# The triangular inverses of a delta-rule stage, divided by rows between VectorE and GpSimd

## What was changed

Both solves are divided by rows of the inverse. VectorE computes rows 0 to 5 of every column (`SHARED = 6`). GpSimd computes rows 6 and up for columns 6 to 30, with a scratch tile `part_pool` of its own: for the first solve all columns at once, once the blocks are in, ahead of its page loads; for the second, seven columns behind each of the loads of page groups 8 to 11. The two engines don't wait for each other within a solve, since a row of the inverse needs only itself and the block. The turn and the store of the inverse wait for both.

```diff
@@ -1299,6 +1299,7 @@
         page_steps += [("p_apply", x - 1)]
 
     EARLY = GROUP + 2
+    SHARED = 6
     STEPS = [("decay", ORDER[0])]
 
     def score_steps(i):
@@ -1386,6 +1387,7 @@
         eg, dec_t = eg_dec_t[:, 0], eg_dec_t[:, 1]
         blk, x = (st.sb(s, [P, NGROUP, BLK, BLK]) for s in ("blk", "x"))
         part = st.sb("part", [P, HALF // 4 * HALF // 4])
+        part_pool = st.sb("part_pool", [P, HALF // 4 * HALF // 4])
         s_blk, s_x = (st.sb(s, [H, TS, TS]) for s in ("s_blk", "s_x"))
         y = mat("y", 3)
         y_s = st.sb("y_s", [P, H, P])
@@ -1420,6 +1422,7 @@
         zeros_set = st.sem("zeros_set")
         block_stored, s_block_stored = [st.sem(f"block_stored{n}") for n in range(NGROUP)], st.sem("s_block_stored")
         block_in, s_block_in = [st.sem(f"block_in{n}") for n in range(NGROUP)], st.sem("s_block_in")
+        low_done = [st.sem(f"low_done{n}") for n in range(NGROUP)]
         solve_done, solve_done_1, s_solve_done, turned_done = st.sem("solve_done"), st.sem("solve_done_1"), st.sem("s_solve_done"), st.sem("turned_done")
         solve_stored, s_solve_stored = [st.sem(f"solve_stored{n}") for n in range(NGROUP)], st.sem("s_solve_stored")
         y_in, y_s_in = [st.sem(f"y_in{b}") for b in range(3)], st.sem("y_s_in")
@@ -1494,6 +1497,7 @@
 
             def store_solved(n):
                 sp.wait_ge((solve_done, solve_done_1)[n], 1)
+                sp.wait_ge(low_done[n], 1)
                 sp.dma_start(solved_t[n * P:(n + 1) * P], x[:, n].rearrange("p c i -> p (c i)")).then_inc(solve_stored[n], 16)
                 sp.wait_ge(turned_done, n + 1)
                 sp.dma_start(solved[n * P:(n + 1) * P], blk[:, n].rearrange("p i c -> p (i c)")).then_inc(solve_stored[n], 16)
@@ -1577,9 +1581,31 @@
                 pool.memset(s, 0.0)
             pool.drain()
             pool.memset(r64[:], 0.0).then_inc(zeros_set, 1)
+            def low_rows(n, columns):
+
+                for c in columns:
+                    rest = BLK - 1 - c
+                    rows = c + 1 - SHARED
+                    t = part_pool[:, 0:rows * rest].rearrange("p (c i) -> p c i", i=rest)
+                    inv, low = x[:, n, SHARED:], blk[:, n]
+                    pool.tensor_tensor(t, inv[:, 0:rows, c:c + 1].to_broadcast([P, rows, rest]),
+                                       low[:, c + 1:BLK, c].rearrange("p (a i) -> p a i", a=1).to_broadcast([P, rows, rest]),
+                                       ALU.mult)
+                    pool.drain()
+                    ins = pool.tensor_tensor(inv[:, 0:rows, c + 1:BLK], inv[:, 0:rows, c + 1:BLK], t, ALU.subtract)
+                    if c == BLK - 2:
+                        ins.then_inc(low_done[n], 1)
+                    pool.drain()
+
+            pool.wait_ge(block_in[0], 16)
+            low_rows(0, range(SHARED, BLK - 1))
             for n in range(NBUF, NPG):
                 pool.wait_ge(used, n - NBUF + 1)
                 load_group(pool, ah, n, GROUPS[n][1], k_dram, vb_dram, pool_dram)
+                if n == 8:
+                    pool.wait_ge(block_in[1], 16)
+                if 8 <= n < 12:
+                    low_rows(1, range(SHARED + 7 * (n - 8), min(SHARED + 7 * (n - 7), BLK - 1)))
 
         @block.tensor
         def _(pe):
@@ -1803,6 +1829,7 @@
                     if j != SAMPLE and group < NGROUP and j == max(0, GROUP * group - 2):
 
                         act.wait_ge((solve_done, solve_done_1)[group], 1)
+                        act.wait_ge(low_done[group], 1)
                         nc.scalar.copy(blk[:, group], x[:, group].rearrange("p c i -> p i c")).then_inc(turned_done, 1)
                         group += 1
                     pe("turn_k", j)
@@ -1862,14 +1889,14 @@
             pe = lambda s, j: dve.wait_ge(pe_step, at_pe[s, j])
             act = lambda s, j: dve.wait_ge(act_step, at_act[s, j])
 
-            def eliminate(inv, low, width, c):
+            def eliminate(inv, low, width, c, rows):
 
                 left = width - 1 - c
-                t = part[0:inv.shape[0], 0:(c + 1) * left].rearrange("p (c i) -> p c i", i=left)
-                tt(t, inv[:, 0:c + 1, c:c + 1].to_broadcast([inv.shape[0], c + 1, left]),
-                   low[:, c + 1:width, c].rearrange("p (a i) -> p a i", a=1).to_broadcast([inv.shape[0], c + 1, left]), ALU.mult)
+                t = part[0:inv.shape[0], 0:rows * left].rearrange("p (c i) -> p c i", i=left)
+                tt(t, inv[:, 0:rows, c:c + 1].to_broadcast([inv.shape[0], rows, left]),
+                   low[:, c + 1:width, c].rearrange("p (a i) -> p a i", a=1).to_broadcast([inv.shape[0], rows, left]), ALU.mult)
                 dve.drain()
-                ins = tt(inv[:, 0:c + 1, c + 1:width], inv[:, 0:c + 1, c + 1:width], t, ALU.subtract)
+                ins = tt(inv[:, 0:rows, c + 1:width], inv[:, 0:rows, c + 1:width], t, ALU.subtract)
                 dve.drain()
                 return ins
 
@@ -1928,19 +1955,19 @@
                 if step == "solve_new":
                     dve.wait_ge(s_block_in, 16)
                     for c in range(TS - 1):
-                        eliminate(s_x, s_blk, TS, c)
+                        eliminate(s_x, s_blk, TS, c, c + 1)
                     dve.sem_inc(s_solve_done, 1)
                     dve.wait_ge(block_in[0], 16)
                     continue
                 if step == "solve_1":
                     if j == 0:
                         dve.wait_ge(block_in[1], 16)
-                    eliminate(x[:, 1], blk[:, 1], BLK, j)
+                    eliminate(x[:, 1], blk[:, 1], BLK, j, min(j + 1, SHARED))
                     if j == BLK - 2:
                         dve.sem_inc(solve_done_1, 1)
                     continue
                 if step == "solve":
-                    eliminate(x[:, 0], blk[:, 0], BLK, j)
+                    eliminate(x[:, 0], blk[:, 0], BLK, j, min(j + 1, SHARED))
                     if j == BLK - 2:
                         dve.sem_inc(solve_done, 1)
                     continue
```

## The computation

```python
m = jnp.where(strict, jnp.einsum('nhcid,nhcjd->nhcij', k_beta, k) * decay, 0.0)
eye = jnp.eye(c, dtype=f32)
t_inv = lax.linalg.triangular_solve(m + eye, jnp.broadcast_to(eye, m.shape),
                                    left_side=True, lower=True, unit_diagonal=True)
u = t_inv @ (v * beta[..., None])
w = t_inv @ (k_beta * jnp.exp(g_cum)[..., None])
...
state, o = lax.scan(step, state.astype(f32), xs)
```

## Where the time went without the edit

| | |
|---|---|
| time, median of 3 runs | 1194.31 us (1193.15 to 1260.51) |
| profiled execution, its own time | 1189.57 us |
| its span, slowest core | 1187.8 us (cores 1159.9 to 1187.8) |
| PE busy | 1021.7 us (86%) |
| DVE busy | 654.8 us (55%) |
| ACT busy | 508.1 us (43%) |
| POOL busy | 187.3 us (16%) |
| granted TensorE clock of the cores | 0.947 to 0.953 |

### Profiler output for the unedited kernel

The page is one execution under the profiler, slowest core; times in us unless marked ns, Lnnn a source line. Parts: engine busy times, 40 slices in busy tenths (PEclk is TensorE's granted clock), DMA queues, the critical chain, the costliest instruction groups (busy, mean ns, idle before and its releaser), DMA issues. The chain is left out here.

```text
span 1187.8 us, 19063 instructions; the slowest of 8 cores (1159.9 to 1187.8 us)
## 1 busy us (share of the span) xinstructions
PE 1021.7 (86%) x7208; PEld 885.5 (75%) x7208; DVE 654.8 (55%) x1508; ACT 508.1 (43%) x1044; POOL 187.3 (16%) x190
## 2 busy tenths in 40 slices
PE   3999999999999997389889868388988973889996
PEld 3999999999999997344444667276776763889996
DVE  5652105737727775278788548458534421566763
ACT  3663111612512525268678433334534441444443
POOL 3793000000010100100200103223232200000000
PEclk9999999999999999589999988889999996899999
DMA  6563212241151223572400356748787423734541
GB/s 164 132 151 95 77 46 63 73 126 48 67 150 34 101 52 121 154 199 51 142 10 1 76 119 187 224 117 241 233 237 241 138 70 102 260 107 177 169 152 38
DMA packets 135501, 146.83 MB, mean 124 GB/s; under 512 B 50746, under 2 KB 111706, under 8 KB 134386
## 3 DMA queue, kind: packets, MB, share of 16 engines
q1 hardware_dynamic: 122066, 103.08, 30.7%
q0 software_dynamic: 11520, 40.93, 10.4%
q10 hardware_dynamic: 1824, 1.60, 0.5%
HBM read 120.49 MB, written 25.09 MB: 123 GB/s over the span
## 5 line engine op out<-in xcount | busy, mean ns | idle before, releaser
L496 PE MATMUL proj_acc<-proj_xh,proj_w_hi 128*128 128x412 f32 (+2 forms) x608 | 207.1, 341 | 8.9 <-DVE proj_w_lo L443 8.9
L498 PE MATMUL proj_acc<-proj_xh,proj_w_lo 128*128 128x412 f32 (+2 forms) x608 | 206.0, 339 | 0.0
L497 PE MATMUL proj_acc<-proj_xl,proj_w_hi 128*128 128x412 f32 (+2 forms) x608 | 205.8, 339 | 0.0
L496 PEld LDWEIGHTS proj_acc<-proj_xh,proj_w_hi 128*128 128x128 f32 x608 | 115.8, 190 | 10.0 <-issue 9.5
L497 PEld LDWEIGHTS proj_acc<-proj_xl,proj_w_hi 128*128 128x128 f32 x608 | 115.7, 190 | 0.6
L498 PEld LDWEIGHTS proj_acc<-proj_xh,proj_w_lo 128*128 128x128 f32 x608 | 115.6, 190 | 0.2
L483 PE MATMUL proj_acc<-proj_r_hi,proj_xh 128*128 128x260 f32 x272 | 80.3, 295 | 21.3 <-DVE proj_xl L628 17.2
L1231 POOL DMA_INDIRECT ahead_kvp<-in_pool,ahead_index x64 | 60.9, 952 | 206.6 <-PE gdn_pout L1644 161.8
L566 ACT CAST proj_w_hi<-proj_w_raw 128x512 fp32r<-128x512 f32 x56 | 31.8, 615 | 131.1 <-PE proj_acc L498 116.6
L142 DVE SCALAR_TENSOR_TENSOR proj_y<-proj_x,proj_par,proj_y 128x412 f32<-128x412 f32 (+1 forms) x120 | 81.8, 681 | 9.0
L917 PE MATMUL pattn_z<-pattn_sp,consts 128*128 128x512 f32 (+2 forms) x136 | 67.9, 616 | 16.9 <-DVE pattn_sp L1171 12.1
(11 more groups left out here) (314 smaller groups left out, 2246.6 us busy)
## 6 DMA issues: line engine op xcount, KB each, us to landing
finish_w_raw<-in_w_finish SPq DMA_DIRECT2D x48, 512.0 KB, 4.3
tmp_gdn_kv<-proj_y SPq DMA_DIRECT2D x8, 1028.0 KB, 5.0
proj_x_raw<-in_x SPq DMA_DIRECT2D x16, 512.0 KB, 5.0
gdn_kv<-tmp_gdn_kv SPq DMA_DIRECT2D x16, 512.0 KB, 6.1
proj_w_raw<-in_w_proj SPq DMA_DIRECT2D x15, 512.0 KB, 4.8
proj_w_raw<-in_w_gdn SPq DMA_DIRECT2D x12, 512.0 KB, 4.5
out_vb<-proj_ring SPq DMA_DIRECT2D x32, 130.0 KB
pattn_v<-out_vb SPq DMA_DIRECT2D x16, 256.0 KB, 7.4
```

The source lines that it names most:

```text
L496: pe.matmul(out, w_hi[:, b, c], xh[:, c, cols], start=(c == 0), stop=False)
L497: pe.matmul(out, w_hi[:, b, c], xl[:, c, cols], start=False, stop=False)
L498: mm = pe.matmul(out, w_lo[:, b, c], xh[:, c, cols], start=False, stop=(c == KC - 1))
```

## A guess before measuring

The prediction took VectorE's first solve, ahead of the matmul waiting for the inverse, as the bound, with page group 3's load holding TensorE. It summed +4 - 2 = +2 us to 1,196 us, between 1,186 and 1,208.

## On the chip

Change in run time: +1.7%.

The changed kernel took 1218.87 us (median of 4 runs, 1215.66 to 1272.21), the kernel before on the same chip 1198.85 us (median of 4). The ratio is 1.0171, with a 95% interval of 1.0106 to 1.0235: slower, by about 20 us; whether by more than 2% is not resolved. Ratios leave out executions in which the cores of one die ran slower together, as happens now and then with every kernel here; the upper ends of the ranges are such executions.

What follows compares the result with a forecast made beforehand.

Steps and rivals of the forecast that it cites:

- +4 in the first solve: First solve: late load of page group 3 delays the last chunk's scores, so it ends near 757 us, +4 instead of -8.8.
- -2 in the second: Second solve: VectorE is one of several engines in turn, so 2 us of its 8.8 us saving reach the end.
- GpSimd fits between page loads: Second solve: GpSimd's rows fit between its page loads; counted with the 2 us gain there.
- fixed 0.2 us a call: GpSimd's calls: about 0.2 us per call and drain, its own estimate, within 26 us for 50 calls.
- 2 of VectorE's 8.8 us in the second solve reach the end: Second solve: of 8.8 us taken off VectorE, 2 us shorten the kernel, as several engines take turns.
- 8.8 us leave VectorE in each solve: Both solves: columns 6 to 30 lose 2,925 elements a step, at 3.0 ns 8.8 us off VectorE.
- GpSimd needs 26 us for the first solve's rows: First solve: 16 us of elements at 2.7 ns, 26 us with calls and drains, 704 to 730 us, before VectorE's end.
- The load of group 3 goes out late and TensorE stands for it: First solve: load issued near 730 us instead of 715.3, landing near 742 instead of 729.7; TensorE stands about 12 us.
- The way to slower that the prediction named: First solve: GpSimd's calls average 1.1 us, pages wait until about 770, time 1,225 us; slower by over 2% 0.07.

## Afterwards

### Why the prediction was wrong

The prediction was 1,196 us, a change of +2 us: +4 in the first solve and -2 in the second. The ratio measured was 1.0171 (1.0106 to 1.0235), about +20 us, and the time 1218.87 us, outside its range of 1,186 to 1,208 us.

The main cause: in the second solve GpSimd's drain, standing behind the page loads that GpSimd had just issued, lasted until they had landed, 4.9 to 8.4 us four times. Each load so went out only after the one before had landed and seven columns of rows were done. Loads went out 15 to 24 us apart instead of 12 to 13, and TensorE and the recurrence behind it waited for the pages. With semaphores in place of those drains, and GpSimd's calls where they were, the stretch from the inverse of chunk 0 to that of chunk 10 fell from 147.1 to 122.1 us (124.9 before the change) and the ratio from 1.0171 to 1.0046 (0.9996 to 1.0096). With the second solve alone divided the ratio was 1.0169 and the stretch 148.6 us.

Step by step:

- "GpSimd fits between page loads", in the second solve: this is the step that failed. The rows themselves do fit: without the drains a share of up to seven columns took 3 to 9 us, and the loads around them went out 10 to 14 us apart. But the prediction took a drain as part of a fixed 0.2 us a call, an estimate that no row showed. Measured: 5 to 8 us behind a burst of loads. Instead of -2 us the stretch gave +22 us.
- 2 of VectorE's 8.8 us in the second solve reach the end: once the drains were gone the stretch came to 122.1 us from 124.9, -2.8 us. The size fits, but no row stood behind the 2, and 5.4 us had left VectorE, not 8.8 (its calls sum to 19.5 us, 24.9 before).
- 8.8 us leave VectorE in each solve: in the first only 2.4 us left (calls sum to 22.6 us, 25.0 before), since its calls were slowed while GpSimd computed beside them; in the second, where GpSimd stood still most of the time, 6.8 us left (18.1 us on the core with the longest span, 24.9 before). The prediction priced the slowing at nothing.
- GpSimd needs 26 us for the first solve's rows: it took 29.2 us (699.96 to 729.15). The element price was close (about 2.3 ns, from 0.25 us at 25 elements and 0.58 us at 169); a call with its drain cost about 0.3 us on top of it, not 0.2 (my estimate, from the 29.2 us less 5,850 elements at 2.3 ns, over 50 calls).
- The load of group 3 goes out late and TensorE stands for it: right in kind, and the load did take about 12 us to TensorE (729.96 to 741.64). The reading behind it was wrong: 729.7 us is when the load of group 4 went out, while TensorE scored group 3 at 734.43 us and without a wait. By that, a landing at 742 makes TensorE stand 7.6 us and not 12. It stood 6.4 us, but reached the score 5.0 us later than before, because VectorE was slower (735.2 - 699.9 = 35.3 us after the solve's start; 30.3 before). The length of the first solve rose by 7.8 us, not 4: VectorE was busy 38.9 us in it instead of 39.3 and idle 16.8 us instead of 8.5. With that load moved to the middle of GpSimd's rows, and semaphores for their drains, the first solve was 47.3 us, busy 37.3 and idle 10.1. So the late load is most of what made it longer, and VectorE's slower calls are most of why it got no shorter.
- The way to slower that the prediction named, GpSimd's calls averaging 1.1 us, did not come: 50 calls took 29.2 us, 0.58 us each with their drains.

Left open: why two single executions of the kernel with only the first solve divided differ by 16 us (in the slower one core 0 took 142.4 us from chunk 0 to chunk 10, the median core 126.3). The difference in time between the kernel with the early load and the kernel before isn't resolved either (ratio 1.0044, 0.9999 to 1.0089), nor is why the stages add to 30 us for the whole change where the ratio gives 13 to 28.

### What to carry to other kernels

Before compute is put on an engine that also issues loads, look at what orders its own calls: here a drain behind a load made GpSimd wait 4.2 to 8.4 us for the data, while a semaphore raised by the call let it go on after 0.3 to 0.7 us. The price showed as idle time that the profile puts down to nothing, ending within half a microsecond of a landing. And price an offload from VectorE to GpSimd by what VectorE's calls cost while both run, not by the elements that leave.

### What the runs showed of the hardware

- A drain on GpSimd ended 0.25 to 0.42 us after the loads issued ahead of it had released TensorE, in all 24 cases on eight cores where TensorE waited for them. With a semaphore raised by the call in the drain's place, the next GpSimd call started 0.33 to 0.67 us after the one before it, in all 32 cases, and the transfers went on for 3.7 to 6.0 us more.
- With GpSimd computing, VectorE's tensor-tensor calls on two SBUF inputs took 1.7 to 1.8 times as long (0.67 against 0.40 us, 0.54 against 0.30 us), so that 55% of the elements of columns 1 to 19 cost VectorE more (17.6 us) than all of them alone (16.7 us), and than the same calls with GpSimd mostly standing (12.4 to 12.5 us). GpSimd's own 50 calls sum to 22.2 and 22.6 us in the two cases.
- At three scores that had waited for page loads the granted TensorE clock was 0.50, and they took 1.93 to 1.94 us instead of 1.07. The Trainium skill, "TensorE: Matmul & The Clock Gate", section "Part 1: The HAM clock gate", has two levels of the clock, 1.2 and 2.4 GHz; the rows agree, with 0.50 at such a score and 1.00 from 825 to 838 us of the kernel before.
